# A slot reserved for the second layer's keys and values first holds one expert matrix

### What does this kernel compute?

```python
for l in range(DEPTH):                                    # DEPTH = 2
    h = h + hybrid_mixer(rms_norm(h, g_mix[l]), w_in[l], w_out[l], ...)
    h = h + memory_cross_attention(rms_norm(h, g_ca[l]), rms_norm(mem, g_mem[l]), ca_wq[l], ca_wkv[l], ca_wo[l])
    h = h + hierarchical_moe(rms_norm(h, g_moe[l]), moe_wg[l], moe_bg[l], moe_we[l], moe_be[l],
                             moe_w1[l], moe_w3[l], moe_w2[l])
return rms_norm(h, g_final)

# of memory_cross_attention:
k, v = jnp.split(mn @ wkv, 2, axis=-1)                    # mn: 256 x 1024, wkv: 1024 x 2048
# of hierarchical_moe, for each of 32 experts:
hid = jax.nn.silu(xblk @ w1[eid]) * (xblk @ w3[eid])      # w1, w3: 1024 x 512
return hid @ w2[eid]                                      # w2: 512 x 1024
```

### Which lines change?

Ring slot 3 joins the free slots of the first layer's stream, as the first of them and for one load only (`once`). The first expert's w1 takes it, and `kv` 0 becomes the second load of the stream. Memory weights are kept out of slot 9. The list of ready times of the first layer gets a ninth entry in front, after the sixth of eight key and value products. The first evacuation into slot 3 waits for the first pair's w1 products. `HELD`, the number of loads issued ahead of the overflow stage, is computed from constants.

```diff
-def expert_stream(early, free_slots):
+def expert_stream(early, free_slots, once=()):
...
         if len(stands) < len(free_slots):
             s = free_slots[len(stands)]
         else:
-            s = min(stands, key=lambda s: freed_at(stands[s])[0])
+            s = min((s for s in stands if s not in once and (key[0], s) != ("kv", HALVES)),
+                    key=lambda s: freed_at(stands[s])[0])
         stream.append((key, s, stands.pop(s, None)))
         stands[s] = key
-    return stream, sorted(stands, key=lambda s: freed_at(stands[s])[0]), stands
-
-
-STREAM0, _left, LAST0 = expert_stream(((0, 0), (24, 1), (36, 2)), (4, HALVES, 5, 0, 6, 7, 1, 2))
+    return stream, sorted(stands.keys() - set(once), key=lambda s: freed_at(stands[s])[0]), stands
+
+
+STREAM0, _left, LAST0 = expert_stream(((1, 0), (24, 1), (36, 2)), (KEPT, 4, HALVES, 5, 0, 6, 7, 1, 2), (KEPT,))
...
-HELD = [[key for key, _, _ in st].index(("x", 6 * OV_PAIR)) + len({s for _, s, _ in st}) - 3 for st in STREAM]
+HELD = [[key for key, _, _ in st].index(("x", 6 * OV_PAIR)) + n - 3 for st, n in zip(STREAM, (8, 9))]
...
         if layer == 0:
-            ready = (("kv", 8), ("kv", 8), ("q_proj", 2), ("q_proj", 4), ("att_o", 4), ("att_o", 4), ("att_out", 4),
+            ready = (("kv", 6), ("kv", 8), ("kv", 8), ("q_proj", 2), ("q_proj", 4), ("att_o", 4), ("att_o", 4), ("att_out", 4),
                      ("att_out", 4))
...
     def kv_next_evac(act, n):
+        if n == 0:
+            act.wait_ge(*past("x_w1", 1))
         act.wait_ge(*past("kvx", n + 1, 0))
```

### Where does the old version spend its time?

How to read it: one execution, slowest core, us unless ns; L and a number is a source line. 1 busy time by engine, 2 the same in 40 slices (tenths; PEclk the granted TensorE clock), 3 DMA queues, 4 the chain that set the end, 5 groups by cost and what they waited for, 6 DMA issues and landing times.

```text
span 1489.6 us, 21483 instructions
## 1 busy us (share of the span) xinstructions
PE 1238.1 (83%) x9424; PEld 828.8 (56%) x9424; DVE 425.5 (29%) x975; ACT 293.7 (20%) x663; POOL 35.2 (2%) x43
## 2 busy tenths in 40 slices
PE   9999999997788787677779999998967667666776
PEld 7786758575455454344448785866544434343433
DVE  3776102332021121221214683125212202122122
ACT  3454102211111111000112642221101001100011
POOL 0310000000000000000000400000000000000000
PEclk9999999999899889888899999998979879888789
DMA  9434645379999999999996241963999999999995
GB/s 320 160 113 141 236 158 199 154 303 427 420 426 420 427 425 425 426 426 426 426 352 220 88 156 57 363 258 124 427 427 427 428 425 426 426 427 427 427 427 249
DMA packets 75164, 484.94 MB, mean 326 GB/s; under 512 B 15300, under 2 KB 21692, under 8 KB 48188
## 3 DMA queue, kind: packets, MB, share of 16 engines
q1 hardware_dynamic: 75068, 483.52, 79.8%
HBM read 481.41 MB, written 2.10 MB: 325 GB/s over the span
## 4 chain that ended last, share of the span: by engine, by line
DMA 33%; PE 26%; DVE 2%; ACT 2%; issue 1%; DVEq 0%; SPq 0%; ACTq 0%
DMA ring<-in_moe_w 19%; DMA arena<-in_moe_w 14%; PE ps L1592 7%; PE ps L1084 4%; PE ps L1610 2%; PE ps L1449 2%; PE ps L1246 2%; PE ps L1599 2%; PE ps L1504 2%; PE ps L2043 1%; PE ps L1095 1%; PE ps L1867 0%; PE ps L1476 0%; PE ps L1798 0%; PE ps L1457 0%
## 5 line engine op out<-in xcount | busy, mean ns | idle before, releaser
L1592 PE MATMUL ps<-ring,xnT 128*32 128x256 f32 x2688 | 326.1, 483 | 125.4 <-DMA ring<-in_moe_w 50.8
L1592 PEld LDWEIGHTS ps<-ring,xnT 128*32 128x32 f32 x2688 | 158.8, 133 | 230.8 <-issue 199.8
L1592 PE MATMUL ps<-arena,xnT 128*32 128x256 f32 x912 | 145.3, 483 | 47.4 <-DMA ring<-in_moe_w 40.4
L1084 PE MATMUL ps<-xnT,ring 128*128 128x256 f32 (+1 forms) x768 | 170.5, 381 | 1.4 <-DVE xnT L447 1.0
L1084 PEld LDWEIGHTS ps<-xnT,ring 128*128 128x128 f32 (+1 forms) x768 | 141.1, 186 | 28.3 <-issue 5.3
L1944 DVE SCALAR_TENSOR_TENSOR arena<-arena,ps 128x256 f32<-128x256 f32 x32 | 13.5, 421 | 474.0 <-ACT arena L1888 474.0
L1888 ACT ACTIVATE arena<-ps 128x256 f32<-128x256 f32 x32 | 12.3, 383 | 578.4 <-PE ps L1592 578.4
L1610 PEld LDWEIGHTS ps<-arena,xn 128*128 128x128 f32 x448 | 109.3, 335 | 10.4 <-issue 10.1
L1610 PE MATMUL ps<-arena,xn 128*128 128x128 f32 x448 | 113.2, 406 | 0.0
L1592 PEld LDWEIGHTS ps<-arena,xnT 128*32 128x32 f32 x912 | 65.3, 133 | 73.8 <-issue 65.4
L1958 DVE COPY arena<-ps 32x256 f32<-32x256 f32 x128 | 54.3, 424 | 174.2 <-PE ps L1599 173.4
(11 more groups left out here) (291 smaller groups left out, 1293.1 us busy)
## 6 DMA issues: line engine op xcount, KB each, us to landing
ring<-in_moe_w SPq DMA_DIRECT2D x122, 2048.0 KB, 30.9
arena<-in_moe_w SPq DMA_DIRECT2D x46, 2048.0 KB, 33.9
const<-in_moe_w SPq DMA_DIRECT2D x11, 2048.0 KB, 33.5
ring<-in_w_in SPq DMA_DIRECT2D x10, 2048.0 KB, 8.9
arena<-in_moe_w SPq DMA_DIRECT2D x13, 1024.0 KB, 21.8
const<-in_moe_w SPq DMA_DIRECT2D x13, 1024.0 KB, 24.7
ring<-in_ca_wkv SPq DMA_DIRECT2D x6, 2048.0 KB, 11.7
ring<-in_w_out SPq DMA_DIRECT2D x4, 2048.0 KB, 7.7
```

What stands on the lines that cost most here:

```text
L1084: ins = pe.matmul(ps[0:m, 4 + n % 2, b * T:(b + 1) * T], w[:, k, c0 + b * P:c0 + b * P + m], xnT[:, k, :], start=(k == 0), stop=(k == NK - 1))
L1592: ins = pe.matmul(out, lhs(e, k), half_of(s, k, fh), start=(k == 0), stop=(k == NK - 1))
```

### How long did it take before?

| | before |
|---|---|
| median of 3 runs | 1492.38 us |
| profiled execution, its own time | 1491.37 us |
| its span | 1489.6 us |
| granted TensorE clock, mean | 0.915 |
| TensorE busy (PE) | 1238.1 us, 83% |
| VectorE (DVE) / ScalarE (ACT) busy | 425.5 us / 293.7 us |
| bytes moved by DMA | 484.94 MB, mean 326 GB/s |
| share of the chain that ended last: DMA / PE | 33% / 26% |
| expert matrix loads into ring slots | x122, 2048.0 KB, median 30.9 us from issue to landing |

### What did the forecast say?

The prediction took DMA to bound the first layer's experts, at 426 GB/s. From 1492.4 us it took off 4.9 us for one load and added 0.3 us given back: 1487.8 us, range 1485.8 to 1491.0.

### Faster or slower?

The kernel needs nearly the same time, 0.31% less.

| | before | after |
|---|---|---|
| median | 1492.93 us (14 runs) | 1488.74 us (14 runs) |
| lowest to highest | 1491.14 to 1495.82 us | 1485.51 to 1489.87 us |
| ratio of the runs, 95% interval | | 0.9969 (0.9961 to 0.9976) |
| profiled execution, its own time | 1491.37 us | 1485.51 us |
| its span | 1489.6 us | 1483.7 us |

The ratio is a gain of 4.6 us (3.6 to 5.8), worked out as 0.0031 (0.0024 to 0.0039) of 1492.93 us. Lines of the kernel after stand four to six further down: the expert load L1565 is L1569, the w_in load L512 is L516, L1592 is L1596, L1599 is L1603.

The account below looks back on a forecast made before the run.

Parts of the forecast that it names:

- What bounds the stretch: First layer's experts: DMA bounds the kernel at 426 GB/s while TensorE has idle time; the layer ends on the last matrix.
- The size of the gain: First layer's saturated stretch: one load of 2.097 MB fewer at 426 GB/s, 4.9 us gained, 0.3 us given back.
- Whether DMA has room earlier: Before the first layer's experts, during attention: DMA engines are only 0.42 busy, so a matrix can be loaded there.
- What could give it back in the first pairs: First expert matmuls: backlog shrinks from four loads to three, lasting to about 330; a loss of 0 to 1.5 us.
- What could give it back at the hand-over: Start of layer two: second w_in unit waits for the very last down product, until about 772.6; cost 0 to 1 us.
- The way to 1495.5 us: Hand-over: late w_in unit holds up small parameter loads and the third unit; TensorE waits 8 us in the mixer stretch.
- The new wait of ScalarE: Wait before the first evacuation into slot 3: already met where it stands, so no cost.
- The time: Whole kernel: 1487.8 us predicted, from 1492.4 us; faster by over 0.2% given 0.77.

### Why was the prediction right?

The main cause of the measured 4.6 us (3.6 to 5.8) is that one expert matrix of 2048 KB is loaded before the stretch in which DMA is saturated, and no longer inside it. It is shown from both sides. With the eighth matrix held back until the first pair's w1 products are done, and all else as after the change, the gain was gone: 1492.45 us, ratio 0.9995 (0.9986 to 1.0005). With 1.835 MB left out of the middle of that stretch and nothing loaded earlier, the kernel took 1489.36 us, ratio 0.9969 (0.9957 to 0.9981). These ratios are to a kernel before that took 1494.01 us beside them. The one profiled execution with the bytes left out had its last down product of the first layer 3.0 us earlier, not the 4.3 us that its bytes would take at 426 GB/s; that part rests on the timed runs.

- What bounds the stretch. The prediction said DMA, and that the layer ends on the last matrix. It holds: from 600 to 700 us DMA moves 426 GB/s before and after, TensorE is busy 66.2 and 66.0 us of the 100, and the last down product waits for its matrix in both. The Trainium skill, page "DMA: Bandwidth & Descriptors", section "Measured (HBM→SBUF, 128 partitions, SWDGE, issued from GpSimd)", has 425 GB/s for 16 MB from a single core; the trace agrees, with 426 GB/s for loads issued by SyncE.
- The size of the gain. The prediction said 2.097 MB at 426 GB/s, 4.9 us, with 0.3 us of it given back. At the last down product of the first layer the profiled execution was 4.3 us earlier (766.35 against 770.62), or 4.5 us from its first expert product on. The runs give 4.6 us. With the seventh and the eighth matrix both held back, the same point came at 775.72 us, 5.1 us behind the kernel before, and the kernel took 1499.49 us, 6.0 us more (4.0 to 7.9). So the price per matrix holds in the other direction as well.
- Whether DMA has room earlier. The prediction said that attention leaves it. Between 180 and 220 us DMA's busy share rose from 0.49 to 0.64, with 240 instead of 187 GB/s, and TensorE's busy time stayed at 40.00 us.
- What could give it back in the first pairs. The prediction allowed 0 to 1.5 us, should DMA run dry with one load less behind it. It did not: the windows from 320 to 350 us have DMA shares of 0.98 to 1.05 in the kernel after and 0.99 to 1.05 in the kernel before. From 303 to 320 us, where the stretch begins, DMA moves 2.6 MB in both.
- What could give it back at the hand-over. The prediction allowed 0 to 1 us, since the second layer's second w_in part now waits for the last down product. That part was issued by 768.89 us, right after the product's end at 768.28, and the first mixer product started 4.3 us earlier than before. With every matrix but the first back in its old slot the kernel took 1489.19 us, ratio 0.9972 (0.9960 to 0.9983) against 0.9969: no cost shows, and one below 1 us is not excluded. The way to 1495.5 us, TensorE waiting 8 us in the second mixer for late parts, did not occur: in the profile, no wait of TensorE shows in the 64 us from the first mixer product on, before or after.
- The new wait of ScalarE. The prediction put it at nothing. The first evacuation into slot 3 started at 321.14 us, against 320.8 before, and in both kernels what it waited for last was TensorE's product of the keys and values.
- The time. 1487.8 us was forecast from a median of 1492.4 us; the median over more runs is 1488.74 us, with 1492.93 us for the kernel before. The forecast net gain of 4.6 us is that of the ratio. That it meets it to a tenth is luck: the interval runs from 3.6 to 5.8 us, and no run measures the 0.3 us by itself. The profiled execution after the change gained 5.9 us, of which 1.8 us lie in the second layer, where nothing was forecast.

### What carries over to other kernels?

Where DMA is saturated and the engines wait for it, a byte costs its share of the rate, and what helps is to leave it out or to move it in front of the stretch, into time in which DMA idles. So look for space that is reserved but still empty at that time, even if it can be used only once. And check the price from the other side, by delaying or cutting one load, before the new slot assignment is given the credit.

### What was not expected?

The profiled executions fall in two kinds, which differ by 1.8 us in the second layer, and TensorE's granted clock at the first expert products tells them apart. The spans of before and after differ by 5.9 us. 4.1 us of it are there at the first expert product of the second layer (1034.58 against 1030.48). 5.85 us are there at its last down product (1474.55 against 1468.70), though in between the change only renames slots. (The last down product is L1599 in the kernel before and L1603 in the kernel after.) The windows there, of the kernel before:

```profile
1025.00:1030.00 5.00, 2.35 (x10) 2.22 (x10) 3.57 (x20) 0.30 (x2) 0.00 (x0) 0.50 0.96 413
1030.00:1035.00 5.00, 4.17 (x21) 3.70 (x24) 3.48 (x17) 1.14 (x4) 0.00 (x0) 0.50 0.00 0
1035.00:1040.00 5.00, 5.00 (x64) 2.83 (x60) 3.06 (x15) 0.00 (x0) 0.00 (x0) 0.65 0.02 3
```

And of the kernel after:

```profile
1025.00:1030.00 5.00, 4.09 (x16) 3.90 (x16) 3.57 (x16) 1.14 (x4) 0.00 (x0) 0.62 0.14 59
1030.00:1035.00 5.00, 4.52 (x80) 3.50 (x84) 3.90 (x19) 0.00 (x0) 0.00 (x0) 1.00 0.01 3
1035.00:1040.00 5.00, 5.00 (x63) 4.10 (x54) 0.84 (x2) 0.38 (x1) 0.00 (x0) 1.00 0.95 360
```

Before the experts of the second layer TensorE waits for the router, busy 2.35 of 5.00 us from 1025 to 1030 in the kernel before, and its clock falls to 0.50 (1.2 GHz). In the kernel before it is still there when the first expert products start; in the kernel after it is back at 1.00 (2.4 GHz). The first of these products, before and then after:

```profile
1034.58 0.64 PE L1592 MATMUL ps<-const,xnT 128*32 128x256 f32 x2 [0.83 <-issue]
```

```profile
1030.48 0.43 PE L1596 MATMUL ps<-const,xnT 128*32 128x256 f32 x2 [0.83 <-issue]
```

Those products release the first slots, and DMA stands nearly idle until they do (share 0.02 or less from 1030 to 1040 us before, 0.01 from 1030 to 1035 after). The first load that waits for such a slot, in the queue of the kernel before and then in that of the kernel after:

```profile
1040.31 0.33 SPq L1565 DMA_DIRECT2D const<-in_moe_w  x1
```

```profile
1034.44 0.33 SPq L1569 DMA_DIRECT2D const<-in_moe_w  x1
```

That is 5.7 us after the first expert product before, and 4.0 us after it in the kernel after. The difference of 1.8 us is also what separates the two stretches in the end (439.97 against 438.22 us). This is read from the rows; no run changed the clock alone. All six profiled executions fall in these two kinds, by the first and the last product of the second layer's experts:

| kernel | first two matmuls | first product to last down product |
|---|---|---|
| before | 0.64 us | 439.97 us |
| eighth matrix held back until the first pair's w1 products | 0.64 us | 440.30 us |
| one matrix of the first layer loaded to an eighth | 0.64 us | 440.05 us |
| after | 0.43 us | 438.22 us |
| every matrix but the first in its old slot | 0.42 us | 438.20 us |
| seventh and eighth matrix held back | 0.42 us | 438.24 us |

The kind doesn't follow from being early: the latest of the six starts at full clock too. Nor does it follow from the slots: the kernel before and the one with every matrix but the first in its old slot have the same slots in the second layer and are of different kinds. What decides it stays open. The Trainium skill, page "TensorE: Matmul & The Clock Gate", section "What's actually happening", says that the moment of the clock's return varies from run to run of one kernel. Only one execution of each kernel was profiled, so no run here shows that for one kernel, nor how many of the timed runs are of each kind. The medians of before and after differ by 4.2 us and not by 5.9, and the 4.3 us at the end of the first layer stand ahead of this effect.
